# One-hot matrices laid out by four tokens in place of by two, in a one-core transformer layer with product-key experts

## The chip, the cores and the metric

The kernel runs on one NeuronCore of one Trainium2 chip, as one launch. The metric is the time of the launch on the device in microseconds (us). The comparison before and after is made between medians of several runs.

## What is computed

One layer on 1024 tokens of width 1024, in float32: a gated mixer with a short convolution, then a feed-forward part in which each token takes 16 experts for each of 8 heads out of 16,384 single-neuron experts. The expert part is what matters here:

```python
s1, i1 = lax.top_k(s[:, :, 0], PEER_TOPK)
s2, i2 = lax.top_k(s[:, :, 1], PEER_TOPK)
cand_s = (s1[..., :, None] + s2[..., None, :]).reshape(t, PEER_HEADS, PEER_TOPK * PEER_TOPK)
cand_i = (i1[..., :, None] * PEER_N_KEYS + i2[..., None, :]).reshape(t, PEER_HEADS, PEER_TOPK * PEER_TOPK)
top_s, sel = lax.top_k(cand_s, PEER_TOPK)
idx = jnp.take_along_axis(cand_i, sel, axis=-1)
gate = jax.nn.softmax(top_s, axis=-1).astype(xb.dtype)
u = jnp.take(expert_u, idx, axis=0)
act = jax.nn.gelu(jnp.einsum('thkd,td->thk', u, xb))
v = jnp.take(expert_v, idx, axis=0)
return jnp.einsum('thk,thkd->td', gate * act, v)
```

An expert's number is `i1 * 128 + i2`. Each token so chooses 128 pairs (i1, i2), each with a gate.

## The kernel before

**Two halves.** The tokens are split: A holds 3 blocks of 128 tokens, B holds 5 (640 tokens). For A the experts' rows are gathered one slot at a time by indirect DMA (GpSimd issues them at L734), and VectorE takes dot products (L1127) and adds weighted rows (L1136). For B the kernel computes the product of all 640 tokens with every expert on TensorE and masks it with a dense matrix of gates. Float32 matrix products are made of three float16 ones (high times high, high times low, low times high: L1706, L1707, L1708).

**The order of the work** is one list of units that all engines walk. Each unit is a weight tile of 128 by 2048 that SyncE loads into `stage`, and that ScalarE and VectorE turn into a high and a low float16 part (`make_hi`, L741, and `make_lo`, L1031). After the front part come 64 E units (B times the experts' first matrices), and then 64 W units (times the second ones). An E unit fills four PSUM tiles `psU`, each with 24 matmuls of 320 columns; ScalarE evacuates each tile into `R`, and stores the unit to `a_dram` by a DMA that it issues itself (L978).

**The spread.** Twenty of the E units (40 to 59, `E_SPREAD` and `N_SPREAD`) do a second job between those matmuls: they build the dense gates of B's tokens. For one token the matrix G[i1, i2] (128 by 128) is the product of two one-hot matrices that have the token's 128 choices in the partitions: column k of the first is 1 where i1 = k, column k of the second holds the gate where i2 = k. The gate is split in a high and a low float16 part, so a token takes two matmuls of 128 by 128 by 128, added up in PSUM. Tokens go four at a time: group q has tokens 4q to 4q+3, there are 160 groups, and eight belong to a unit.

- `indices_out` (ScalarE): six transposed tiles of indices and gates go from PSUM into `keys_t16` (float16, both key numbers) and `g_t`.
- `idx_t` (VectorE, once): the gates' high and low parts into `gates16` (L1474, L1476), and a row of the numbers 0 to 127 repeated once for each token into `iota_k2` (L1477).
- `onehot_keys(q)` (VectorE, L1485): one comparison of 1024 float16 elements for a group of four tokens makes the one-hot columns of both keys in `oh_keys`. From the fifth group on it waits for the matmuls of group q-4, since `oh_keys` and `oh_gate` are rings of four.
- `onehot_gate(q)` (VectorE, L1492): one multiplication of 1024 elements makes `oh_gate` with the high and the low gate.
- `spread(r, s)` (TensorE, L1896): twice in each of a unit's four `psU` tiles, behind the third and the seventh of its eight steps of three matmuls, a burst of eight matmuls into one `psX` tile. The stationary operand is a slice of `oh_keys`, the moving one a slice of `oh_gate`; both take the 128 keys of one token, so they step over the tokens that lie between.
- `spread_out` (ScalarE, L741 `Z<-psX`): copies the `psX` tile (four tokens, 512 columns) into `gbuf`, and after eight of them issues a store of the unit to `g_dram` (L974), in the same queue as the store to `a_dram`. `psX` is a ring of four, too.

In the spread units VectorE also has one `make_lo` and the rows of A (two u rows and two v rows a unit); its order is written out in the loop over the units. In `Z` lie `keys_t16`, `gates16`, `oh_keys` and `oh_gate`; the trace calls all of them `Z`.

**The layout before.** `oh_keys` and `oh_gate` are `[ring, n, c, k, t]` with n = 2 pairs of tokens, c = 2 (key one and key two, or high and low gate), k = 128 keys and t = 2 tokens. The matmul's slice fixes n, c and t, and steps through k: one float16 element in two, 4 bytes apart.

Of the kernel before, what the change touches and what calls it, by code (L numbers as in the profile page):

```python
# [15 lines left out]
P = 128  # L16
# [275 lines left out]
def trunk_layer(nc, x, c_row, w_cond, b_col, w_front, ln_g, ln_b, w_spat, b_spat, conv_w,  # L292
                ln1_g, ln1_b, keys_t, u_units, v_units, u_rows, v_rows, ln2_g, ln2_b, out):
    with ExitStack() as ctx:
# [6 lines left out]
        def v3(ap, a):  # L301
            return ap.rearrange("p (a b) -> p a b", a=a)
# [32 lines left out]
        def zone(at, n, dt=F32):  # L335
            z = Z[:, at:at + n]
            return z.bitcast(dt) if dt != F32 else z
# [87 lines left out]
        row_at += [R1[:, 1024 * i:1024 * (i + 1)] for i in range(5)]  # L425
        row_at += [zone(5120, 1024)]
        a_ring = v3(R1[:, :], 4)

        keys_t16 = zone(15300, 640, F16).rearrange("p (n c t) -> p n c t", c=2, t=2)
        gates16 = zone(15940, 640, F16).rearrange("p (n c t) -> p n c t", c=2, t=2)  # L430
        g_t = zone(16580, 640)
        iota_k2 = v3(zone(17220, 128, F16), P)
        gbuf = [zone(4096 * i, 4096).rearrange("p (k t) -> p k t", t=32) for i in range(2)]

        oh_keys = zone(8192, 4 * 512, F16).rearrange("p (r n c k t) -> p r n c k t", r=4, n=2, c=2, t=2)
        oh_gate = zone(10240, 4 * 512, F16).rearrange("p (r n c k t) -> p r n c k t", r=4, n=2, c=2, t=2)

        A_t = [v3(zone(2560 * i, 2560), 4) for i in range(2)]
# [299 lines left out]
        def _(act):  # L739
            def activation(dst, src, func=ACT.Copy, scale=1.0):  # L740
                return nc.scalar.activation(dst, src, func, scale=scale)  # L741
# [74 lines left out]
            def indices_out(lo, hi):  # L816

                for i in range(lo, hi):
                    kind, (first, last) = i // 2, SPLIT["B"][i % 2]
                    a = X_IDX + i  # L820
                    n, at = (last - first) * P, slice(first * P, last * P)
                    wait_x(act, a)
                    if kind < 2:
                        pairs = slice(first * P // 2, last * P // 2)
                        activation(keys_t16[:, pairs, kind, :], psX[a % 4][:, 0:n].rearrange("p (n t) -> p n t", t=2)
                                   ).then_inc(x_free[a % 4], 1)
                    else:
                        activation(g_t[:, at], psX[a % 4][:, 0:n], ACT.Copy, GS).then_inc(x_free[a % 4], 1)

# [185 lines left out]
        def _(dve):  # L1015
# [453 lines left out]
            def idx_t():  # L1469
                for i in range(4):  # L1470
                    a = X_IDX + 5 - i
                    dve.wait_ge(x_free[a % 4], a // 4 + 1)
                by_pair = g_t.rearrange("p (n t) -> p n t", t=2)
                step(V.tensor_copy(gates16[:, :, 0, :], by_pair))  # L1474
                settle()
                step(V.tensor_tensor(gates16[:, :, 1, :], by_pair, gates16[:, :, 0, :], ALU.subtract))  # L1476
                step(V.tensor_copy(iota_k2, iota_i[:, :].unsqueeze(2).to_broadcast([P, P, 2])))  # L1477
                settle()

            def onehot_keys(q):  # L1480

                if q >= 4:
                    dve.wait_ge(x_ready, X_G + q - 3)
                at = keys_t16[:, 2 * q:2 * q + 2, :, :].rearrange("p n c t -> p (n c) t").unsqueeze(2).to_broadcast([P, 4, P, 2])
                V.tensor_tensor(oh_keys[:, q % 4].rearrange("p n c k t -> p (n c) k t"),  # L1485
                                iota_k2.unsqueeze(1).to_broadcast([P, 4, P, 2]), at, ALU.is_equal).then_inc(oh_keys_ready, 1)

            def onehot_gate(q):
                dve.wait_ge(oh_keys_ready, q + 1)
                at = gates16[:, 2 * q:2 * q + 2, :, :].unsqueeze(3).to_broadcast([P, 2, 2, P, 2])  # L1490
                both = oh_keys[:, q % 4, :, 1:2, :, :].to_broadcast([P, 2, 2, P, 2])
                V.tensor_tensor(oh_gate[:, q % 4], both, at, ALU.mult).then_inc(oh_ready, 1)  # L1492

            def product(g):
                dve.wait_ge(a_in[g % 2], 16 * (g // 2 + 1))
# [200 lines left out]
        def _(pe):  # L1696
# [139 lines left out]
            for n, (x, kind, u) in enumerate(UNITS):  # L1836
                if kind == "W":
                    break
                hl = (h_hi[x], h_lo[x])
                if (x, kind, u) == ("A", "M", 13):  # L1840
                    pe.wait_ge(mod_ready, 1)
                    ps = x_tile(X_MOD)
                    nc.tensor.transpose(ps[:, 0:P], modc[:, :], ident[:, :]).then_inc(x_ready, 1)
                if (x, kind, u) in H_AT:
                    name, lo, hi = H_AT[x, kind, u]
                    pe.wait_ge(norm_ready, 3 if name == "HB" else 4)
                    transposes(name, lo, hi)
                if (x, kind, u) == ("B", "V", 0):
                    pe.wait_ge(h_split, 3 * KD)
                if (x, kind, u) == ("A", "Q", 0):  # L1850
                    pe.wait_ge(h_split, 4 * KD)
                if kind == "U" and u == 0:
                    pe.wait_ge(norm_ready, 3 if x == "A" else 5)
                    pe.wait_ge(mask_ready, 1 + (x == "B"))
                    mix(x, 0, 4)
                if kind == "M":
                    if u == 0:
                        pe.wait_ge(evC_free, EVC[x] + 4)
                    if u == 2:
                        pe.wait_ge(evA_free, EVA[x] + 7)  # L1860
                        pe.wait_ge(evB_free, EVB[x] + 10)
                    feature_unit(n, (yb[x], hl, ya[x], hl)[u % 4])
                elif (x, kind) == ("B", "O"):
                    if u == 0:
                        for b in range(DB):
                            if b == 0:
                                o_first(x, [(n + c, T_O + c, 0) for c in range(4)])
                                continue
                            for c in range(4):
                                token_tile(n + c, T_O + 4 * b + c, b, mg[x])  # L1870
                                if b == 3 and c % 2:
                                    pe.wait_ge(norm_ready, 5 + 2)
                                    transposes("H2B", 2 * c - 2, 2 * c + 2)
                elif (x, kind) == ("B", "Q") and u < 2:
                    if u == 0:
                        first_heads(n)
                    else:
                        q_scores("B", n - 1, 0)
                elif (x, kind, u) == ("A", "O", 0):
                    o_first(x, [(n, T_OF[n] + b, b) for b in range(SB)])  # L1880
                elif kind == "U" and u < 2:
                    feature_unit(n, hl, mix_between(x, u))
                elif kind in "VO":
                    wait_w(n)
                    for b in range(NBLK[x]):
                        token_tile(n, T_OF[n] + b, b, hl if kind == "V" else mg[x])
                elif kind == "E" and E_SPREAD <= u < E_SPREAD + N_SPREAD:
                    def spread(r, s):
                        if s not in (2, 6):
                            return  # L1890
                        q = 8 * (u - E_SPREAD) + 2 * r + (s == 6)
                        pe.wait_ge(oh_ready, q + 1)
                        ps = x_tile(X_G + q)
                        for t in range(4):
                            for c in range(2):
                                ins = mm(ps[:, t * P:(t + 1) * P], oh_keys[:, q % 4, t // 2, 0, :, t % 2],  # L1896
                                         oh_gate[:, q % 4, t // 2, c, :, t % 2],
                                         start=(c == 0), stop=(c == 1))
                        ins.then_inc(x_ready, 1)
                    feature_unit(n, hl, spread)  # L1900
                elif (x, kind, u) == ("B", "E", E_SPREAD - 1):
                    def gates_between(r, s):
                        if (r, s) == (1, 2):
                            pe.wait_ge(gate_ready, 2)
                            index_tiles(4, 6)
                    feature_unit(n, hl, gates_between)
                else:
                    feature_unit(n, hl)
                if UNITS[n - 1][1] == "Q" and UNITS[n - 1] != ("B", "Q", 0):
                    q_scores(UNITS[n - 1][0], n - 1, UNITS[n - 1][2])  # L1910
                if (x, kind, u) == ("B", "E", E_SPREAD - 2):
                    pe.wait_ge(s_shift, 2)
                    index_tiles(0, 4)
# [85 lines left out]
```

## Time and profile before

| | us |
|---|---|
| median of 3 runs | 2959.52 |
| lowest and highest | 2949.57 and 2973.87 |
| the profiled execution's own time | 2973.87 |
| its span in the profile | 2972.1 |

The profile is of the run that took longest of the three, 14.35 us above the median. The span is what the trace's rows add up to; 1.8 us of the execution's own time lie outside it. In rows of the trace "PE" is TensorE's matmuls, "PEld" its weight loads, DVE is VectorE, ACT ScalarE, POOL GpSimd; `ACTq` is a DMA that ScalarE issues. A timeline row that ends in "x8" merges eight instructions in a row, from the start of the first to the end of the last.

### The profile page before, as it was taken

The numbers are of one execution on the slowest core, as the hardware profiler recorded it, in microseconds if no ns is written. First come the engines' busy times: TensorE is split into PE (matmuls) and PEld (weight loads), VectorE is DVE, ScalarE is ACT, GpSimd is POOL, SyncE is SP. The second block draws the span as 40 slices with busy tenths as digits, with TensorE's granted clock in tenths as the row PEclk, the third lists the DMA queues.
The fourth block names the chain that finished last, engine by engine and source line by source line (L and its number), as shares of the span: only waits on it lengthen the run. The fifth ranks groups of instructions, "written<-read, shape, count | busy, mean of one in ns | idle before, by whom it ended". The sixth has DMA issues, their size and how long they took to land.

```text
span 2972.1 us, 47374 instructions
## 1 busy us (share of the span) xinstructions
PE 2842.2 (96%) x19184; PEld 1846.0 (62%) x19184; DVE 2515.2 (85%) x4708; ACT 885.1 (30%) x1321; POOL 1009.5 (34%) x778
## 2 busy tenths in 40 slices
PE   4999999998999898999999999999999999999998
PEld 3666686776677776777777676777544444444443
DVE  6786556987887779999999998998699999999877
ACT  3333432221111332332323343444222222222223
POOL 0000000002775025555444522222365556555410
PEclk9999999999999999999999999999999999999999
DMA  8899653433999357998888899999999999999973
GB/s 330 331 348 368 223 192 128 142 122 142 389 392 379 141 204 282 353 329 327 327 324 293 335 327 304 314 317 324 351 414 414 405 399 409 396 412 400 361 260 137
DMA packets 266235, 917.54 MB, mean 309 GB/s; under 512 B 20464, under 2 KB 102432, under 8 KB 222752
## 3 DMA queue, kind: packets, MB, share of 16 engines
q1 hardware_dynamic: 63968, 427.91, 37.3%
q0 software_dynamic: 110592, 402.70, 36.4%
q10 hardware_dynamic: 91456, 83.89, 8.4%
q8 instruction: 152, 2.49, 0.3%
q14 instruction: 67, 0.55, 0.1%
HBM read 771.79 MB, written 142.63 MB: 308 GB/s over the span
## 4 chain that ended last, share of the span: by engine, by line
PE 70%; issue 11%; DMA 6%; DVE 5%; ACTq 3%; ACT 2%; POOL 2%; SPq 0%; DVEq 0%; POOLq 0%
PE psU L1706 17%; PE psU L1707 17%; PE psU L1708 17%; PE psX L1706 5%; PE psX L1707 5%; PE psX L1708 5%; DMA stage<-in_w_front 3%; ACTq L978 3%; PE psX L1896 2%; DMA rows<-in_v_rows,idx_sp 1%; ACT w L741 1%; DVE w L1031 1%; POOL rows L734 1%; DMA stage<-in_u_units 1%; POOL stage L734 0%
## 5 line engine op out<-in xcount | busy, mean ns | idle before, releaser
L1706 PE MATMUL psU<-hB,w 128*128 128x320 f16 (+2 forms) x3104 | 932.7, 301 | 33.1 <-ACT Z L741 10.8
L1707 PE MATMUL psU<-hB,w 128*128 128x320 f16 (+2 forms) x3104 | 932.7, 301 | 0.0
L1708 PE MATMUL psU<-hB,w 128*128 128x320 f16 (+2 forms) x3104 | 931.9, 301 | 0.0
L1031 DVE SCALAR_TENSOR_TENSOR w<-stage,w 128x2048 f16<-128x2048 f32 x176 | 402.7, 2289 | 127.6 <-ACT w L741 127.6
L741 ACT ACTIVATE w<-stage 128x2048 f16<-128x2048 f32 x176 | 335.8, 1908 | 493.4 <-PE psX L1708 351.4
L1706 PEld LDWEIGHTS psU<-hB,w 128*128 128x128 f16 x3104 | 306.7, 99 | 147.1 <-issue 29.2
L734 POOL DMA_INDIRECT rows<-in_u_rows,idx_sp x200 | 265.7, 1328 | 383.0 <-DVE rows L1127 247.2
L1708 PEld LDWEIGHTS psU<-hB,w 128*128 128x128 f16 x3104 | 306.8, 99 | 119.8
L1707 PEld LDWEIGHTS psU<-hB,w 128*128 128x128 f16 x3104 | 306.6, 99 | 112.4
L734 POOL DMA_INDIRECT rows<-in_v_rows,idx_sp x205 | 257.9, 1258 | 286.4 <-DVE rows L1127 188.2
L1706 PE MATMUL psX<-w,Z 128*128 128x512 f16 x768 | 291.7, 380 | 3.1 <-DVE Z L1627 2.9
L1707 PE MATMUL psX<-w,Z 128*128 128x512 f16 x768 | 291.8, 380 | 0.0
L1708 PE MATMUL psX<-w,Z 128*128 128x512 f16 x768 | 291.8, 380 | 0.0
L1706 PE MATMUL psU<-w,Z 128*128 128x512 f16 (+1 forms) x768 | 265.9, 346 | 9.8 <-DVE Z L1102 4.3
L1136 DVE SCALAR_TENSOR_TENSOR acc_sp<-rows,weight_sp,acc_sp 128x1024 f32<-128x1024 f32 x205 | 258.3, 1292 | 17.0 <-DMA rows<-in_v_rows,idx_sp 13.2
L1707 PE MATMUL psU<-w,Z 128*128 128x512 f16 (+1 forms) x768 | 265.9, 346 | 0.0
L1708 PE MATMUL psU<-w,Z 128*128 128x512 f16 (+1 forms) x768 | 265.8, 346 | 0.0
L741 ACT ACTIVATE R<-psU 128x320 f32<-128x320 f32 (+1 forms) x296 | 127.0, 432 | 435.3 <-PE psU L1708 435.1
L1127 DVE SCALAR_TENSOR_TENSOR rows<-rows,h_sp 128x1024 f32<-128x1024 f32 x200 | 239.6, 1221 | 16.4 <-DMA rows<-in_u_rows,idx_sp 15.1
L741 ACT ACTIVATE Z<-psU 128x320 f32<-128x320 f32 (+3 forms) x228 | 98.8, 447 | 455.6 <-PE psU L1708 414.6
L1706 PE MATMUL psU<-Z,w 128*128 128x384 f16 (+1 forms) x640 | 206.4, 322 | 0.6 <-ACT Z L741 0.6
L1707 PE MATMUL psU<-Z,w 128*128 128x384 f16 (+1 forms) x640 | 206.3, 322 | 0.0
(262 smaller groups left out, 4440.3 us busy)
## 6 DMA issues: line engine op xcount, KB each, us to landing
stage<-in_u_units SPq DMA_DIRECT2D x64, 1024.0 KB, 9.0
stage<-in_v_units SPq DMA_DIRECT2D x64, 1024.0 KB, 8.0
stage<-in_w_front SPq DMA_DIRECT2D x48, 1024.0 KB, 8.5
hl_dram<-w SPq DMA_DIRECT2D x48, 1024.0 KB, 6.2
w<-hl_dram SPq DMA_DIRECT2D x48, 1024.0 KB, 7.3
a_dram<-R ACTq DMA_DIRECT2D x64, 640.0 KB, 9.3
g_dram<-Z ACTq DMA_DIRECT2D x20, 2048.0 KB, 16.2
Z<-a_dram SPq DMA_DIRECT2D x32, 1280.0 KB, 11.7
```

What stands on the lines that cost most here:

```text
L734: pool.indirect_dma_start(row_at[r], None, u_rows if table == "u" else v_rows, bass.IndirectOffsetOnAxis(ap=idx_sp[:, slot:slot + 1], axis ...
L741: return nc.scalar.activation(dst, src, func, scale=scale)
L978: act.dma_start(a_dram[u // 2, :, 2 * (u % 2):2 * (u % 2) + 2, :], v3(a_ring[:, u % 4, :], 2)).then_inc(a_stored[u % 4], 16)
L1031: V.scalar_tensor_tensor(w[:, n % NW, 1, :], stage[:, v % 2, :], WS, w[:, n % NW, 0, :], ALU.mult, ALU.subtract).then_inc(lo_done, 1)
L1127: V.scalar_tensor_tensor(row_at[r], row_at[r], 1.0, h2_sp[:, slot % SB, :], ALU.mult, ALU.mult, accum_out=dots[:, c % 8, j:j + 1]).then_in ...
L1136: V.scalar_tensor_tensor(dst, row_at[r], weight_sp[:, slot:slot + 1], dst, ALU.mult, ALU.add).then_inc(row_used, 1)
L1706: mm(ps, lhs[0](k), rhs[0](k), start=start and s == 0, stop=False)
L1707: mm(ps, lhs[0](k), rhs[1](k), start=False, stop=False)
L1708: last = mm(ps, lhs[1](k), rhs[0](k), start=False, stop=stop and s == n - 1)
L1896: ins = mm(ps[:, t * P:(t + 1) * P], oh_keys[:, q % 4, t // 2, 0, :, t % 2], oh_gate[:, q % 4, t // 2, c, :, t % 2], start=(c == 0), stop= ...
```

## The change

The arrays of the spread get another order of dimensions. Four tokens lie side by side (t = 4) where before two did (t = 2), and the dimension n of pairs goes away: `oh_keys` and `oh_gate` become `[ring, c, k, t]`. `keys_t16` and `gates16` become two plain rows of 640 tokens (`[c, token]`), where before key one and key two of a pair lay in turn. `iota_k2` with each number twice becomes `iota_k4` with each number four times. The matmul's slices now fix c and t, and step through k one element in four, 8 bytes apart. The rings keep their sizes. Each engine has the same instructions in the same order, with the same shapes; only `iota_k4` is twice as long (512 elements for 256), and the waits and semaphores are the same.

```diff
@@ -425,15 +425,13 @@
         row_at += [R1[:, 1024 * i:1024 * (i + 1)] for i in range(5)]
         row_at += [zone(5120, 1024)]
         a_ring = v3(R1[:, :], 4)
-
-        keys_t16 = zone(15300, 640, F16).rearrange("p (n c t) -> p n c t", c=2, t=2)
-        gates16 = zone(15940, 640, F16).rearrange("p (n c t) -> p n c t", c=2, t=2)
+        keys_t16 = v3(zone(15300, 640, F16), 2)
+        gates16 = v3(zone(15940, 640, F16), 2)
         g_t = zone(16580, 640)
-        iota_k2 = v3(zone(17220, 128, F16), P)
+        iota_k4 = v3(zone(17220, 256, F16), P)
         gbuf = [zone(4096 * i, 4096).rearrange("p (k t) -> p k t", t=32) for i in range(2)]
-
-        oh_keys = zone(8192, 4 * 512, F16).rearrange("p (r n c k t) -> p r n c k t", r=4, n=2, c=2, t=2)
-        oh_gate = zone(10240, 4 * 512, F16).rearrange("p (r n c k t) -> p r n c k t", r=4, n=2, c=2, t=2)
+        oh_keys = zone(8192, 4 * 512, F16).rearrange("p (r c k t) -> p r c k t", r=4, c=2, t=4)
+        oh_gate = zone(10240, 4 * 512, F16).rearrange("p (r c k t) -> p r c k t", r=4, c=2, t=4)
 
 
         A_t = [v3(zone(2560 * i, 2560), 4) for i in range(2)]
@@ -821,9 +819,7 @@
                     n, at = (last - first) * P, slice(first * P, last * P)
                     wait_x(act, a)
                     if kind < 2:
-                        pairs = slice(first * P // 2, last * P // 2)
-                        activation(keys_t16[:, pairs, kind, :], psX[a % 4][:, 0:n].rearrange("p (n t) -> p n t", t=2)
-                                   ).then_inc(x_free[a % 4], 1)
+                        activation(keys_t16[:, kind, at], psX[a % 4][:, 0:n]).then_inc(x_free[a % 4], 1)
                     else:
                         activation(g_t[:, at], psX[a % 4][:, 0:n], ACT.Copy, GS).then_inc(x_free[a % 4], 1)
 
@@ -1470,26 +1466,25 @@
                 for i in range(4):
                     a = X_IDX + 5 - i
                     dve.wait_ge(x_free[a % 4], a // 4 + 1)
-                by_pair = g_t.rearrange("p (n t) -> p n t", t=2)
-                step(V.tensor_copy(gates16[:, :, 0, :], by_pair))
-                settle()
-                step(V.tensor_tensor(gates16[:, :, 1, :], by_pair, gates16[:, :, 0, :], ALU.subtract))
-                step(V.tensor_copy(iota_k2, iota_i[:, :].unsqueeze(2).to_broadcast([P, P, 2])))
+                step(V.tensor_copy(gates16[:, 0, :], g_t))
+                settle()
+                step(V.tensor_tensor(gates16[:, 1, :], g_t, gates16[:, 0, :], ALU.subtract))
+                step(V.tensor_copy(iota_k4, iota_i[:, :].unsqueeze(2).to_broadcast([P, P, 4])))
                 settle()
 
             def onehot_keys(q):
 
                 if q >= 4:
                     dve.wait_ge(x_ready, X_G + q - 3)
-                at = keys_t16[:, 2 * q:2 * q + 2, :, :].rearrange("p n c t -> p (n c) t").unsqueeze(2).to_broadcast([P, 4, P, 2])
-                V.tensor_tensor(oh_keys[:, q % 4].rearrange("p n c k t -> p (n c) k t"),
-                                iota_k2.unsqueeze(1).to_broadcast([P, 4, P, 2]), at, ALU.is_equal).then_inc(oh_keys_ready, 1)
+                at = keys_t16[:, :, 4 * q:4 * q + 4].unsqueeze(2).to_broadcast([P, 2, P, 4])
+                V.tensor_tensor(oh_keys[:, q % 4, :, :, :], iota_k4.unsqueeze(1).to_broadcast([P, 2, P, 4]), at,
+                                ALU.is_equal).then_inc(oh_keys_ready, 1)
 
             def onehot_gate(q):
                 dve.wait_ge(oh_keys_ready, q + 1)
-                at = gates16[:, 2 * q:2 * q + 2, :, :].unsqueeze(3).to_broadcast([P, 2, 2, P, 2])
-                both = oh_keys[:, q % 4, :, 1:2, :, :].to_broadcast([P, 2, 2, P, 2])
-                V.tensor_tensor(oh_gate[:, q % 4], both, at, ALU.mult).then_inc(oh_ready, 1)
+                at = gates16[:, :, 4 * q:4 * q + 4].unsqueeze(2).to_broadcast([P, 2, P, 4])
+                both = oh_keys[:, q % 4, 1:2, :, :].to_broadcast([P, 2, P, 4])
+                V.tensor_tensor(oh_gate[:, q % 4, :, :, :], both, at, ALU.mult).then_inc(oh_ready, 1)
 
             def product(g):
                 dve.wait_ge(a_in[g % 2], 16 * (g // 2 + 1))
@@ -1893,8 +1888,7 @@
                         ps = x_tile(X_G + q)
                         for t in range(4):
                             for c in range(2):
-                                ins = mm(ps[:, t * P:(t + 1) * P], oh_keys[:, q % 4, t // 2, 0, :, t % 2],
-                                         oh_gate[:, q % 4, t // 2, c, :, t % 2],
+                                ins = mm(ps[:, t * P:(t + 1) * P], oh_keys[:, q % 4, 0, :, t], oh_gate[:, q % 4, c, :, t],
                                          start=(c == 0), stop=(c == 1))
                         ins.then_inc(x_ready, 1)
                     feature_unit(n, hl, spread)
```

## Rows read from the trace of the kernel before

**Rows 1.** The page: span, then busy time, share and instructions of each engine.
```profile
span 2972.1 us, 47374 instructions
...
PE 2842.2 (96%) x19184; PEld 1846.0 (62%) x19184; DVE 2515.2 (85%) x4708; ACT 885.1 (30%) x1321; POOL 1009.5 (34%) x778
```

**Rows 2.** The page, part 4: the chain that ended last, shares by line.
```profile
PE psU L1706 17%; PE psU L1707 17%; PE psU L1708 17%; PE psX L1706 5%; PE psX L1707 5%; PE psX L1708 5%; DMA stage<-in_w_front 3%; ACTq L978 3%; PE psX L1896 2%; DMA rows<-in_v_rows,idx_sp 1%; ACT w L741 1%; DVE w L1031 1%; POOL rows L734 1%; DMA stage<-in_u_units 1%; POOL stage L734 0%
```

**Rows 3.** Busy time by stretch: the twenty spread units.
```profile
core 0: us, PE busy (x) PEld busy (x) DVE busy (x) ACT busy (x) POOL busy (x), PEclk, DMA share, GB/s
1698.00:2075.00 377.00, 350.10 (x3196) 267.89 (x3197) 341.97 (x480) 151.11 (x279) 99.75 (x87) 0.95 0.94 314
```

**Rows 4.** Timeline of PE, one burst at full clock and the next: start, us, what.
```profile
1711.60 0.62 PE L1896 MATMUL psX<-Z 128*128 128x128 f16 x8
1712.06 0.30 PE L1706 MATMUL psU<-hB,w 128*128 128x320 f16 x1
...
1713.69 0.62 PE L1896 MATMUL psX<-Z 128*128 128x128 f16 x8
```

**Rows 5.** Groups by shape, PE, whole span: matmuls of 128 float16 columns.
```profile
L1896 PE MATMUL psX<-Z 128*128 128x128 f16 x1280 | 103.1, 223 | 28.9 <-ACT Z L741 25.2 <-DVE Z L1492 3.6
...
L1708 PE MATMUL psU<-hB,w 128*128 128x128 f16 x32 | 5.4, 219 | 0.0
```

**Rows 6.** Groups by shape, weight loads, 1698 to 2075 us.
```profile
L1896 PEld LDWEIGHTS psX<-Z 128*128 128x128 f16 x1280 | 88.8, 99 | 44.0 <-DVE Z L1492 23.1 <-issue 8.8
L1707 PEld LDWEIGHTS psU<-hB,w 128*128 128x128 f16 x639 | 63.9, 100 | 20.0
```

**Rows 7.** Timeline of ACT at the ends of spread units, stores and what follows.
```profile
1717.14 0.38 ACTq L974 DMA_DIRECT2D g_dram<-Z  x1
...
1717.56 11.21 ACTq L978 DMA_DIRECT2D a_dram<-R  x1
1728.82 0.20 ACT L741 ACTIVATE dots<-dots 128x2 f32<-128x2 f32 x1 [9.66 <-DVE acc_sp L1136]
...
1737.29 0.38 ACTq L974 DMA_DIRECT2D g_dram<-Z  x1
...
1754.00 0.38 ACTq L974 DMA_DIRECT2D g_dram<-Z  x1
```

**Rows 8.** By line, the g_dram store: count, durations in ns, first and last start.
```profile
L974 ACTq DMA_DIRECT2D g_dram<-Z x20: 377/377/379, 1717.1 to 2075.2; - x20
```

**Rows 9.** Timeline of PE, the wait behind that store.
```profile
1729.66 0.62 PE L1896 MATMUL psX<-Z 128*128 128x128 f16 x8 [3.27 <-ACT Z L741]
```

**Rows 10.** Groups by shape, 1690 to 2085 us: what else the change touches.
```profile
L1492 DVE TENSOR_TENSOR Z<-Z 128x1024 f16<-128x1024 f16 x160 | 110.2, 689 | 2.8
L1485 DVE TENSOR_TENSOR Z<-Z 128x1024 f16<-128x1024 f16 x160 | 109.7, 686 | 24.3 <-PE psX L1896 24.3
...
L741 ACT ACTIVATE Z<-psX 128x512 f32<-128x512 f32 x160 | 92.3, 606 | 98.3 <-PE psX L1896 98.3
...
L1477 DVE CAST Z<-iota_i 128x256 f16<-128x256 int32 x1 | 0.3, 287 | 0.0
```

**Rows 11.** By line, gates(): ns min/median/max; slices of 12-byte pitch, then contiguous.
```profile
L1452 DVE TENSOR_TENSOR gate_sp<-gate_sp,acc_sp x1: 680/680/680, 716.0 to 716.0; 128x384 f32<-128x384 f32 x1
L1452 DVE TENSOR_TENSOR Z<-Z x1: 824/824/824, 1673.3 to 1673.3; 128x640 f32<-128x640 f32 x1
```

**Rows 12.** Groups by shape, DVE, whole span: three plain references.
```profile
L1420 DVE TENSOR_TENSOR acc_sp<-acc_sp,iota_jk 128x768 f16<-128x768 f16 x16 | 8.9, 557 | 0.6
...
L1286 DVE TENSOR_TENSOR Z<-Z 128x1280 f32<-128x1280 f32 x4 | 6.0, 1491 | 0.1
...
L1428 DVE TENSOR_TENSOR acc_sp<-acc_sp 128x768 f16<-128x768 f16 x2 | 1.9, 958 | 0.1
```

**Rows 13.** Timeline of PE, a burst at the lower clock.
```profile
1808.38 1.06 PE L1896 MATMUL psX<-Z 128*128 128x128 f16 x8
1809.24 0.47 PE L1706 MATMUL psU<-hB,w 128*128 128x320 f16 x1
```

## The prediction

> **What bounds the kernel now.** I read the page first, then the chain, then the stretch of the twenty spread units. On the page TensorE is busy for 96% of the span [rows 1], and the chain that ended last is mostly its matmuls: the three lines of the split products have 66% between them, and the bursts of the spread, L1896, 2% [rows 2]. So what is added to TensorE's row of work at one place comes out at the end, nearly one to one, unless it fills a gap that is there already. The change touches one stretch, from 1698 to 2075 us, 377 us long. In it TensorE is busy for 350 us and VectorE for 342 us, at a granted clock of 0.95 [rows 3]. So the two are close, and I have to ask which one sets the pace.
>
> The timeline answers. At full clock a burst of eight starts at 1711.60, the split products go on at 1712.06, and the next burst starts at 1713.69 [rows 4]. That is 0.46 us for eight matmuls (57.5 ns each) and 2.09 us from burst to burst. A unit has eight bursts: 16.7 us, which is just the distance of two stores in a unit without a stall, 1737.29 to 1754.00 [rows 7]. Twenty such units would take 160 x 2.09 = 334 us. The stretch takes 43 us more. Of these, 29 us are idle time ahead of the bursts, 25.2 of them put down to ScalarE [rows 5]. The rest is mainly the lower level of the clock (1.2 GHz for 2.4), which follows some of these gaps: there a burst takes 0.86 us, from 1808.38 to 1809.24, 107 ns a matmul [rows 13].
>
> What stops ScalarE is to be seen at the end of a unit. It issues the store to g_dram at 1717.14, and the store to a_dram right behind it holds its queue for 11.2 us, so that it copies no PSUM tile until that store is out at 1728.8 [rows 7]. TensorE fills its ring of four psX tiles, and waits 3.27 us until 1729.66 [rows 9]. That unit is 20.15 us long where an undisturbed one is 16.71. Over the stretch the 20 stores lie from 1717.1 to 2075.2 us [rows 8]: 358.1 us for 19 distances, 40.6 us more than 19 x 16.71.
>
> **The change part by part.**
>
> *VectorE, 320 operations.* They keep 1024 elements, and take 686 and 689 ns [rows 10]. A plain float32 operation costs (1491 - 824) / 640 = 1.042 ns an element and 157 ns fixed [rows 11, 12]. The one-hot operations so cost (686 - 157) / 1024 = 0.52 ns an element, two a cycle. The comparison L1420 whose innermost runs are of 16 elements has (557 - 157) / 768 = 0.52 ns as well [rows 12]. Runs of four lie between runs of two and of sixteen, which are equally fast, so I take 0. The bad end is L1428 in its form with an innermost step of 0: 958 ns for 768, 1.04 ns an element [rows 12], which would be 320 x 1024 x 0.52 ns = 172 us. A gain is left out, since no two-operand row is quicker than two a cycle.
>
> *TensorE's bursts, 1280 matmuls and as many weight loads.* This is the term that decides, and no row has an operand at a pitch of 8 bytes. What rows show: at 4 bytes the matmul record has 223 ns on average, low-clock ones among them, and 219 ns where operands are contiguous [rows 5]; loads have 99 and 100 ns [rows 6]. So the pitch of 4 bytes is free. The lower end of the cost at 8 bytes is therefore 0, and the matmul stays at 57.5 ns. 
> Here a page of the Trainium skill speaks against this. Advanced Engine Details and Errata, section SBUF Cachelines, has lines of 16 bytes, and full speed with two hits on a line; a pitch of 8 bytes still has two. By it the term is 0. Vector Engine (DVE) Microarchitecture Reference, section 5.2, says that a port keeps its full rate only while elements come in runs of at least two adjacent 4-byte words. The row with the 12-byte pitch agrees with that. By it, carried over to TensorE, there is a cost.
>
> *The sum of the stretch.* A burst goes from 0.46 to 8 x 112 = 0.90 us, the distance to 2.53, and 160 of them take 404 us. VectorE's 342 us lie beneath that, and it waits for its ring more often than the 24.3 us of now [rows 10]. The gaps shrink. In the unit that I followed TensorE comes to the tile it must wait for 9.25 us after the store's issue (12.52 - 3.27), which is 4.4 bursts. Each is 0.44 us later, so it comes 1.9 us later, and 1.4 of 3.27 us stay. At that rate 19 of the 43 us are left. The stores' queue also gets 3.5 us more a unit to drain, which takes more of it away. So between 0 and 22 us are left; I take 10. Sum: 404 + 10 = 414 us for 377, so **+37 us**. The ends are 160 x 2.486 + 0 = 398 (+21) and 160 x 2.56 + 22 = 432 (+55).
>
> *The rest.* iota_k4 has 256 elements more than the 287 ns operation [rows 10]: 0.13 to 0.27 us, once, ahead of the first burst. The four ScalarE copies into keys_t16 and the cast into gates16 change from runs of two to contiguous rows, each once; I set them at 0, within 1 us either way. The copies out of psX keep their form, 606 ns [rows 10].
>
> The profiled execution took 2973.9 us, so it would become 3010.9. Its run was the longest of three; on the median of 2959.5 the same +37 us gives **2996.5 us**. 1% is 30 us, about what a measurement of this kernel can tell from no change.
>
> **The rivals.**
>
> *The pitch of 8 bytes is free as well.* Then nothing that TensorE or VectorE does changes, all waits stay, and the time is 2959.5 us. For it: 4 bytes cost nothing, and the rate of 8.9 bytes a ns may be one column a cycle and no limit at all. ScalarE also reads psX with 512 bytes between successive elements, and takes 606 ns for 512, no sign of a penalty [rows 10], though that is PSUM. The rule of two hits in Advanced Engine Details and Errata (the Trainium skill) makes the same forecast. Against it stands the strided row of gates(), which loses 123 of 557 ns. This is the rival on the other side: not slower.
>
> *Loads and matmuls no longer overlap.* If both read at the slow rate and take turns, a matmul takes up to 2 x 112 = 224 ns. Midway, at 160 ns, a burst is 1.28 us and the stretch 160 x 2.91 = 466 us: +89 us with no gaps left, about 3050 us. It decides from the point where a load is longer than the matmul ahead of it. Against it: at both levels of the clock the loads are hidden now.
>
> *VectorE loses its two elements a cycle.* It then has 342 + 172 = 514 us of work in the stretch and is the bound, +137 us, about 3097 us. Only an operand with an innermost step of 0 does that in the trace, and none has it here.
>
> **How the numbers follow.** The forecast has 0.58, a free pitch 0.32, lost overlap 0.06, a slower VectorE 0.02, and 0.02 is for something that makes it faster by over 1%. Of the forecast's own range, 21 to 55 us, I put 0.72 above 30 us: 0.42 slower, 0.16 within 1%. A free pitch is 0.31 within and 0.01 faster by scatter. Slower: 0.42 + 0.06 + 0.02 = 0.50. Same: 0.16 + 0.31 = 0.47. Faster: 0.03. The range takes in the free pitch with the lowest run of now, 2950, and goes up to 3040, which leaves out lost overlap and most of the rest. The forecast's own range is 2980 to 3015.
>
> **What would show it.** Right: in the timeline of PE a burst at full clock takes 0.86 to 0.93 us in place of 0.46, two stores to g_dram lie about 20 us apart, the stretch is near 414 us, VectorE's operations keep 686 and 689 ns, and its idle time ahead of L1485 grows well over 24 us. The idle time ahead of L1896 falls from 29 us. Wrong: bursts stay at 0.46 us (the free pitch), or they pass 1.2 us (lost overlap), or L1485 takes over 1 us. If bursts are longer and the total is not, TensorE had more cover than the 43 us of gaps let me see.

## The result and the profile after

| | before | after |
|---|---|---|
| median, us | 2955.64 (4 runs, 2949.57 to 2973.87) | 3008.59 (4 runs, 3007.05 to 3011.53) |
| ratio | | 1.0174, 95% interval 1.0152 to 1.0195 |
| span of the profiled execution, us | 2972.1 | 3008.3 |

The change makes the kernel slower by 53 us, 1.7%. The median of before is 2955.64 us with a fourth run added, where the prediction had 2959.5 from three. The two profiled executions differ by only 36 us in their spans. Both numbers matter below.

The timeline of PE in the changed kernel, a burst of the spread, the split product that follows, and the next burst. Columns as in [rows 4], to which it answers:

```profile
1714.18 1.11 PE L1891 MATMUL psX<-Z 128*128 128x128 f16 x8
1715.11 0.32 PE L1701 MATMUL psU<-hB,w 128*128 128x320 f16 x1
...
1716.76 1.10 PE L1891 MATMUL psX<-Z 128*128 128x128 f16 x8
```

The burst takes 1715.11 - 1714.18 = 0.93 us where it took 0.46, so 116 ns a matmul for 57.5, and the distance of two bursts is 2.58 us for 2.09. The read from the start of one instruction to the start of the next is what counts; the record itself, 1.11 us, has the tail of the last matmul in it.

The groups by shape of the changed kernel, 1690 to 2135 us, answer to [rows 5, 10]:

```profile
L1891 PE MATMUL psX<-Z 128*128 128x128 f16 x1280 | 176.6, 295 | 5.4 <-DVE Z L1487 5.4
L1891 PEld LDWEIGHTS psX<-Z 128*128 128x128 f16 x1280 | 145.9, 116 | 16.7 <-DVE Z L1487 5.7
L1480 DVE TENSOR_TENSOR Z<-Z 128x1024 f16<-128x1024 f16 x160 | 110.2, 689 | 47.7 <-PE psX L1891 45.1
L1487 DVE TENSOR_TENSOR Z<-Z 128x1024 f16<-128x1024 f16 x160 | 110.2, 689 | 2.8
```

VectorE's one-hot operations keep their 689 ns. Its idle time ahead of L1480 went from 24.3 to 47.7 us: it now waits for the ring of one-hot tiles, which TensorE gives back late. The idle time of TensorE ahead of the bursts went from 28.9 to 5.4 us, and ScalarE's part of it is gone. The record of the matmul grew from 223 to 295 ns, and that of the weight load from 99 to 116.

By line, the g_dram stores of the changed kernel (to be held against [rows 8]), then the stretch by window, and two stores in a row from the timeline of ACT, as in [rows 7]:

```profile
L970 ACTq DMA_DIRECT2D g_dram<-Z x20: 377/377/379, 1721.2 to 2112.6; - x20
```

```profile
core 0: us, PE busy (x) PEld busy (x) DVE busy (x) ACT busy (x) POOL busy (x), PEclk, DMA share, GB/s
1698.00:2115.00 417.00, 415.46 (x3215) 341.05 (x3216) 349.84 (x482) 155.66 (x279) 99.98 (x87) 0.99 0.87 287
```

```profile
1741.76 0.38 ACTq L970 DMA_DIRECT2D g_dram<-Z  x1
1742.18 5.54 ACTq L974 DMA_DIRECT2D a_dram<-R  x1
...
1762.35 0.38 ACTq L970 DMA_DIRECT2D g_dram<-Z  x1
```

The 19 distances between stores add up to 391.4 us, 33.3 us more than in the first profile of before. The first store comes 4 us later as well (1721.2 for 1717.1), so the stretch up to the last store grows by 37.4 us. A unit is 20.59 us long, and 19 x 20.59 = 391.2: after the first one there is no unit with a gap to speak of. The issue of the a_dram store still takes 5.54 us, but TensorE doesn't wait for it any more. The granted clock is 0.99 for 0.95: with the gaps, the time at the lower clock is all but gone too. So in the profiles the change is what was expected, and TensorE sets the pace alone. What is open: where the other 17 us of the step in the medians come from, and which operand of the matmul is the slow one.

### The profile page after: what moved, and what is told of

Read it like the earlier page. It is cut to its first block and busy times, and to the rows that moved or that the text cites. A ratio compares the mean times of both kernels' runs of the same rounds, so it can differ in the third digit from the quotient of the medians.

```text
span 3008.3 us, 47374 instructions
## 1 busy us (share of the span) xinstructions
PE 2899.3 (96%) x19184; PEld 1915.4 (64%) x19184; DVE 2522.6 (84%) x4708; ACT 887.4 (29%) x1321; POOL 1007.0 (33%) x778
## 5 line engine op out<-in xcount | busy, mean ns | idle before, releaser
L1701 PE MATMUL psU<-hB,w 128*128 128x320 f16 (+2 forms) x3104 | 930.2, 300 | 36.2 <-ACT Z L739 12.0
```

Of the source, the lines that this page charges most:

```text
L1701: mm(ps, lhs[0](k), rhs[0](k), start=start and s == 0, stop=False)
```

## The experiments

**Which operand: the moving one alone.** The kernel before, with the gates' one-hot matrix laid out by four tokens.

```diff
-oh_gate = zone(10240, 4 * 512, F16).rearrange("p (r n c k t) -> p r n c k t", r=4, n=2, c=2, t=2)
+oh_gate = zone(10240, 4 * 512, F16).rearrange("p (r c k n t) -> p r n c k t", r=4, n=2, c=2, t=2)
```

> The kernel before with oh_gate alone laid out by four tokens: the moving operand has a pitch of 8 bytes, the stationary one (oh_keys) keeps 4. If each operand's stream has its own limit of about 8.9 bytes a ns, the moving one alone makes the matmul 115 ns: a burst at full clock takes 0.93 us as in the changed kernel, two bursts lie 2.57 us apart, and the time is that of the changed kernel, 3005 to 3010 us. Rival one, the two streams share one limit (4 + 4 bytes in 57.5 ns now): 12 bytes take 86 ns, a burst 0.69 us, the distance 2.33 us, about 2970 us. Rival two, only the stationary operand counts: 0.46 us and the time of before, 2955 us.

Measured: 3008.49 us, ratio to before 1.0177 (1.0136 to 1.0219). Its timeline of PE, a burst and what follows:

```profile
1903.00 1.09 PE L1896 MATMUL psX<-Z 128*128 128x128 f16 x8
1903.91 0.32 PE L1706 MATMUL psU<-hB,w 128*128 128x320 f16 x1
```

The burst is 0.91 us, and the time is that of the changed kernel. The moving operand alone accounts for the whole change. The shared limit falls (0.69 us was its forecast), and so does the rival by which only the stationary operand counts. VectorE's L1492 writes runs of two here, 8 bytes apart, and keeps its time (691 ns), so it is out as a cause:

```profile
L1492 DVE TENSOR_TENSOR Z<-Z 128x1024 f16<-128x1024 f16 x160 | 110.5, 691 | 2.8
```

**The stationary operand alone.** The changed kernel, with the gates' matrix back at two tokens.

```diff
-oh_gate = zone(10240, 4 * 512, F16).rearrange("p (r c k t) -> p r c k t", r=4, c=2, t=4)
+oh_gate = zone(10240, 4 * 512, F16).rearrange("p (r n c k t) -> p r c k n t", r=4, n=2, c=2, t=2)
...
+                def pairs(ap):
+                    return ap.rearrange("p c k (n t) -> p c k n t", t=2)
+                V.tensor_tensor(oh_gate[:, q % 4], pairs(both), pairs(at), ALU.mult).then_inc(oh_ready, 1)
```

> The changed kernel with oh_gate back at two tokens: the stationary operand has a pitch of 8 bytes, the moving one 4. VectorE's L1487 writes runs of two elements and may take somewhat longer than 689 ns. If each stream has its own limit, the weight load takes 115 ns, no matmul can start sooner than its load, and a burst takes 0.93 us again: 3005 to 3010 us. Rival one, a shared limit: 0.69 us a burst, about 2970 us. Rival two, only the moving operand counts, since loads have room beside the matmuls: 0.46 us, about 2955 us.

Measured: 2985.97 us, ratio 1.0106 (1.0065 to 1.0147). The total is none of the three that were expected, but the burst is that of the second rival. The timeline of PE, the groups by shape (1690 to 2120 us), two rows of VectorE's timeline and the g_dram stores by line say why:

```profile
1904.06 0.64 PE L1893 MATMUL psX<-Z 128*128 128x128 f16 x8
1904.53 0.30 PE L1703 MATMUL psU<-hB,w 128*128 128x320 f16 x1
```

```profile
L1489 DVE TENSOR_TENSOR Z<-Z 128x1024 f16<-128x1024 f16 x160 | 169.6, 1060 | 2.8
L1480 DVE TENSOR_TENSOR Z<-Z 128x1024 f16<-128x1024 f16 x160 | 108.9, 680 | 0.0
...
L1893 PE MATMUL psX<-Z 128*128 128x128 f16 x1280 | 104.9, 224 | 41.6 <-DVE Z L1489 41.6
L1893 PEld LDWEIGHTS psX<-Z 128*128 128x128 f16 x1280 | 86.0, 115 | 71.6 <-DVE Z L1489 67.8
```

```profile
1804.15 1.05 DVE L1489 TENSOR_TENSOR Z<-Z 128x1024 f16<-128x1024 f16 x1
1805.04 0.68 DVE L1480 TENSOR_TENSOR Z<-Z 128x1024 f16<-128x1024 f16 x1
```

```profile
L970 ACTq DMA_DIRECT2D g_dram<-Z x20: 377/377/379, 1712.5 to 2082.0; - x20
```

The burst is 0.47 us, as before: the pitch of 8 bytes of the stationary operand costs the burst nothing, though its load's record grows to 115 ns. The 30 us come from VectorE, by an edit that was meant to be neutral. Its output now jumps to the other pair's tile, 1 KB away, after every two elements, and the multiplication's record grows to 1060 ns for 689. Records of VectorE overlap, so its price is read from start to start: the next operation starts 0.89 us behind this one, and 0.60 us behind it in the kernel before. Eight times 0.29 us are 2.3 us a unit. VectorE has no idle time ahead of L1480, and a unit is 369.5 / 19 = 19.45 us long, 2.3 us more than the 17.12 us that VectorE alone needs (the last experiment shows this number). TensorE waits 41.6 us for it ahead of the bursts. This run so measures the stationary operand by its burst alone; its total says nothing of it.

**The price by itself, for twenty pairs of pitches.**

```diff
-ins = mm(ps[:, t * P:(t + 1) * P], oh_keys[:, q % 4, t // 2, 0, :, t % 2],
-         oh_gate[:, q % 4, t // 2, c, :, t % 2],
+ins = mm(ps[:, t * P:(t + 1) * P], still[:, at0:at0 + pl * P:pl],
+         still[:, 4096 + at0:4096 + at0 + pm * P:pm],
```

> A measurement of the disputed cost by itself. The matmuls of the spread read slices of hB (which nothing writes there) in place of the one-hot matrices, so the dense gates and half B of the result are left out; each of the twenty spread units has another pair of pitches for stationary and moving operand, in float16 elements: (1,1), (2,2), (1,3), (3,1), (3,3), (1,4), (4,1), (4,4), (1,6), (6,1), (1,8), (8,1), (8,8), (1,16), (16,1), (1,32), (32,1), (2,4), (4,2), (1,1). If SBUF is read at 8.9 bytes walked a ns without an end, a matmul takes 57.5 ns at pitches 1 and 2, 86 at 3, 115 at 4, 173 at 6, 230 at 8, 460 at 16, 920 at 32. If the limit is one line of 16 bytes each 1.8 ns, it is the same up to 8 elements, and stays at 230 ns for 16 and 32. If the limit is half rate wherever less than two elements lie in 8 bytes, it is 57.5 at 3 elements or 107, and 107 to 115 from 4 on, at 8 and 32 as well. Loads and moving operands are told apart by the pairs with a 1.

The total (3008.71 us, one run) mixes the twenty pairs and says nothing by itself. Measured, from the timeline of PE: the time from the start of a burst to the start of the next split product, over eight, in stretches at full clock. Stationary pitch 1 unless given, in elements of 2 bytes:

| moving pitch, elements | bytes | ns a matmul | 16-byte lines in 128 columns | ns a line |
|---|---|---|---|---|
| 1 | 2 | 56 | 16 | |
| 2 (stationary 2) | 4 | 57.5 | 32 | 1.80 |
| 3 | 6 | 87.5 | 48 | 1.82 |
| 4 | 8 | 114 | 64 | 1.78 |
| 6 | 12 | 169 | 96 | 1.76 |
| 8 | 16 | 225 | 128 | 1.76 |
| 16 | 32 | 229 | 128 | 1.79 |
| 32 | 64 | 215 | 128 | 1.68 |

With the moving operand contiguous, and the stationary one at 3, 4, 6, 8, 16 and 32 elements, a matmul took 56, 55, 56, 61, 62 and 65 ns at most. Stationary 4 and moving 2 took 59; stationary 8 and moving 8 took 230. Rows of the timeline of this kernel, for moving 3, moving 4, stationary 4, moving 8, stationary 8, moving 16 and moving 32, in this order:

```profile
1737.78 0.86 PE L1902 MATMUL psX<-hB 128*128 128x128 f16 x8
1738.48 0.30 PE L1708 MATMUL psU<-hB,w 128*128 128x320 f16 x1
...
1795.28 1.09 PE L1902 MATMUL psX<-hB 128*128 128x128 f16 x8
1796.19 0.32 PE L1708 MATMUL psU<-hB,w 128*128 128x320 f16 x1
...
1815.25 0.61 PE L1902 MATMUL psX<-hB 128*128 128x128 f16 x8
1815.69 0.30 PE L1708 MATMUL psU<-hB,w 128*128 128x320 f16 x1
...
1894.40 1.98 PE L1902 MATMUL psX<-hB 128*128 128x128 f16 x8
1896.20 0.32 PE L1708 MATMUL psU<-hB,w 128*128 128x320 f16 x1
...
1920.65 0.65 PE L1902 MATMUL psX<-hB 128*128 128x128 f16 x8
1921.14 0.30 PE L1708 MATMUL psU<-hB,w 128*128 128x320 f16 x1
...
1966.89 2.02 PE L1902 MATMUL psX<-hB 128*128 128x128 f16 x8
1968.73 0.32 PE L1708 MATMUL psU<-hB,w 128*128 128x320 f16 x1
...
2011.68 1.90 PE L1902 MATMUL psX<-hB 128*128 128x128 f16 x8
2013.40 0.32 PE L1708 MATMUL psU<-hB,w 128*128 128x320 f16 x1
```

The second of the three forms fits: for the moving operand the price goes by lines of 16 bytes, one each 1.7 to 1.8 ns, and stops growing once each element has a line of its own. The form without an end falls at 16 elements (229 ns and not 460), and the half-rate form falls at 3 elements (87.5 ns, neither 57.5 nor 107) and at 8. At a pitch of 4 bytes the moving operand stands exactly at the limit: 32 lines by 1.8 ns are 57.5 ns, and its 128 columns at full clock take 56 when they are contiguous.

**Before, once more.** No edit; a second profile of the same kernel.

> The kernel before, unchanged, for a second profile. The measured step is 53 us and the two profiled executions differ by 36 us in their spans, while the burst's part (160 bursts by 0.47 us less the gaps that vanished) is as forecast. Theory: the first profile of before was of a run with more stalls of ScalarE's queue than the median run; a second one with a time near 2955 us has its stores to g_dram over about 340 to 350 us in place of 358, and idle time ahead of the bursts well under 29 us. Rival: the stretch has the same 358 us, and the difference lies elsewhere in the kernel.

Measured: 2952.2 us in one run. By line, its g_dram stores; then the groups by shape, 1690 to 2120 us:

```profile
L974 ACTq DMA_DIRECT2D g_dram<-Z x20: 377/377/379, 1716.9 to 2052.5; - x20
```

```profile
L1485 DVE TENSOR_TENSOR Z<-Z 128x1024 f16<-128x1024 f16 x160 | 109.7, 686 | 4.9 <-PE psX L1896 4.9
L1896 PE MATMUL psX<-Z 128*128 128x128 f16 x1280 | 100.3, 220 | 17.3 <-ACT Z L741 10.7 <-DVE Z L1492 6.5
```

The 19 distances add up to 335.6 us, against 358.1 [rows 8]. Those 22.5 us cover the 21.7 by which the spans differ (2950.4 and 2972.1). The wait for ScalarE is 10.7 us for 25.2 [rows 5]. So the stalls of the stretch vary from run to run, and the profile that the prediction read had a good many more of them than this one, whose time of 2952.2 us is near the median. Held against this second profile, the changed kernel's distances are 391.4 - 335.6 = 55.8 us longer, and its span 57.9 us; the medians differ by 53.

**The stall taken away, in both kernels.** The two stores of a spread unit change places.

```diff
+                    act.wait_ge(tile_free, t + 4)
+                    act.dma_start(a_dram[u // 2, :, 2 * (u % 2):2 * (u % 2) + 2, :], v3(a_ring[:, u % 4, :], 2)
+                                  ).then_inc(a_stored[u % 4], 16)
                     if E_SPREAD <= u < E_SPREAD + N_SPREAD:
...
-                    act.wait_ge(tile_free, t + 4)
-                    act.dma_start(a_dram[u // 2, :, 2 * (u % 2):2 * (u % 2) + 2, :], v3(a_ring[:, u % 4, :], 2)
-                                  ).then_inc(a_stored[u % 4], 16)
```

> The kernel before with the two stores of a spread unit in the other order: a_dram first, g_dram behind it. Theory: the gaps ahead of the bursts come from ScalarE being held in the issue of the a_dram store behind the large g_dram store; with a unit's time between the g_dram store and the next a_dram store nothing is held, a_dram issues take 0.33 us, the idle time put down to ScalarE falls from 10.7 (second profile) or 25.2 us (first) to about 0, and the 19 distances between stores go to about 320 to 330 us from 335.6 or 358. The time falls by 8 to 20 us, to 2936 to 2948. Rival: the gaps come from VectorE, which has 342 us of work in the stretch, or the stall only moves to another issue; then the time stays at 2950 to 2960 us.

> The changed kernel with the same exchange of the two stores. Theory: in the changed kernel the stall of ScalarE (5.4 to 8.1 us in each unit) ends before TensorE comes to the psX tile that it would need, so taking it away changes nothing: 3006 to 3011 us, bursts 0.93 us, stores 20.6 us apart. Against e4 the step is then 60 to 72 us, the full price of 160 bursts by 0.47 us (75 us) less what VectorE's own waits hid. Rival: the stall still costs in the changed kernel, and the time falls by over 5 us.

Measured for the kernel before with the exchange of the two stores: 2944.86 us (12 runs, 2941.19 to 2948.04), ratio 0.9969 (0.9952 to 0.9986). For the changed kernel with it: 3008.45 us (5 runs), ratio to before 1.0190 (1.0167 to 1.0213). The stores to g_dram by line, of the kernel before and then of the changed one, both with the exchange; then, of the first of the two, the groups by shape (1690 to 2120 us) and the stretch by window:

```profile
L977 ACTq DMA_DIRECT2D g_dram<-Z x20: 377/377/1343, 1718.1 to 2043.4; - x20
...
L973 ACTq DMA_DIRECT2D g_dram<-Z x20: 377/377/1222, 1720.2 to 2111.4; - x20
```

```profile
L1485 DVE TENSOR_TENSOR Z<-Z 128x1024 f16<-128x1024 f16 x160 | 109.6, 685 | 0.0
L1896 PE MATMUL psX<-Z 128*128 128x128 f16 x1280 | 100.4, 219 | 7.5 <-DVE Z L1492 4.9
```

```profile
1698.00:2050.00 352.00, 347.14 (x3251) 263.72 (x3252) 345.24 (x488) 159.14 (x282) 101.54 (x88) 1.00 1.01 342
```

In the kernel before, the waits for ScalarE are gone from the bursts, the distances add up to 325.3 us, and the scatter of the runs is down to 7 us. What sets the pace then is VectorE, with 345 us of work in 352 us and no idle time ahead of L1485: a unit is 325.3 / 19 = 17.12 us long, where TensorE alone would need 16.71. In the changed kernel the exchange alters nothing (3008.45 for 3008.59), as expected: its distances still add up to 391.2 us, and the stall had ended before TensorE came to it. The step between the two is 63.6 us, of a full price of 160 x 0.47 = 75 us. Of the other 11 us about 8 lay beneath VectorE's work, the 325.3 - 19 x 16.71 us by which VectorE already held the kernel before; where the rest went isn't shown. The kernel before with this exchange is the fastest version here, 0.3% under before.

## Why the prediction was right, and where it missed

**The change of TensorE's rate: right, a limit of reading SBUF as supposed.** Forecast 112 ns a matmul and 0.90 us a burst; measured 116 ns and 0.93 us. The end of 115 to 116 ns that came out of "8.9 bytes a ns" was the better number; 112 lay between it and the lower end, the half rate of 107. As a law it was only half right: the limit is one of lines, 16 bytes each 1.8 ns, which is the same number up to a pitch of 16 bytes. The row of gates() fits with the same figure: 12 bytes each 1.36 ns are 1.81 ns a line [rows 11, 12]. That VectorE's rate could be carried over to TensorE was a guess, and in part luck: one row of VectorE agrees, and no run varies VectorE's pitch.

**The free pitch: fell.** The rule of two hits on a line (the Trainium skill, Advanced Engine Details and Errata, SBUF Cachelines) was the rival's support. Here the trace disagrees, and the measurement decides: with two hits the moving operand loses half its rate at full clock (114 ns), with two and two thirds it takes 87.5 ns, and with four it is free (57.5 ns). The stationary operand hardly minds: 61 to 65 ns where each element has its own line. The rule of adjacent 4-byte words (the Trainium skill, Vector Engine (DVE) Microarchitecture Reference, section 5.2), carried over to TensorE, gave the right sign: a pitch of 4 bytes touches neighbouring words and is free (57.5 ns), one of 8 bytes skips every second word and is slow (114 ns). What decides between it and the lines is the growth beyond: no words are adjacent at 8 bytes nor at 16, and yet the matmul goes from 114 to 225 ns.

**The loads: half wrong.** "The loads would be as slow and stay hidden": they stayed hidden, in bursts of both kinds, but they are not as slow. Their record grows by 17 ns. With the stationary operand alone at 8 bytes, eight loads and eight matmuls go through in 0.47 us, 59 ns a pair, and at 64 bytes in 0.52 us at most, where the moving operand's rate would make one load 64 x 1.8 = 115 and 128 x 1.8 = 230 ns. The moving operand's limit doesn't hold for the loads. Lost overlap did not happen.

**VectorE: right.** 689 ns for 686 and 689, and 47.7 us of idle time for 24.3 ahead of the comparison. The longer iota_k4 and the changed copies were set at next to nothing; ahead of the bursts, up to 1698 us, both profiles have VectorE busy for 1379 us, so nothing speaks against that.

**The sum of the stretch: right against the profile that it was made from, by two errors that cancel.** Forecast +37 us; the stretch up to the last store grew by 37.4 and the span by 36.2. The bursts were 5 us longer than taken (160 x 0.03), and the gaps shrank not to 10 us but to one wait of 5.4 us, for VectorE and not for ScalarE, at the first burst, with none after it.

**The step to the median: wrong.** "On the median of 2959.5 the same +37 us gives 2996.5 us" took the gaps of the profiled run for those of the median run. Their number belongs to the run and not to the kernel: 358.1 us in the one profile, 335.6 in the other. The changed kernel swallows all of them whatever their number, so against a run with fewer gaps it is slower by more. The note that the profiled run was the longest of three stood in the prediction, and its 14 us belonged in the forecast: 37 + 14 = 51 us, for the 53 measured. The step of +37 us was 16 us too small. The time of 2996.5 us missed 3008.6 by only 12, as the median of before came down by 4. It lies within the range of 2950 to 3040, and within the forecast's own range of 2980 to 3015; slower by over 1% had the largest chance, 0.50, over 0.47 for no change. That is a narrow lead.

## What to carry to other kernels

Ask of each strided operand how many 16-byte lines it walks over, and at what rate. Where no row has the pitch itself, a strided row of another engine gives an estimate: here 1.8 ns a line priced TensorE's new slice within 1%, though one such agreement doesn't make it a rule. For float16 matmuls of 128 columns, give the stride to the stationary operand, where it was nearly free up to 64 bytes, and keep the moving one at 4 bytes or less. And when a change fills gaps that vary from run to run, price it against the gaps of a median run: a kernel that waits on a DMA queue in one run and not in the next loses by such a change more than its slowest run shows.

## What the runs showed of the hardware that was not expected

- The stationary operand at a pitch of 8 bytes makes the record of the weight load longer (115 ns, for 99 in [rows 6]) and the burst no longer (0.47 us).
- VectorE's two-byte multiplication writes runs of two elements at a pitch of 8 bytes at full speed (691 ns), but takes 1060 ns when successive runs of two go to places 1 KB apart. An estimate by the prediction's fixed 157 ns: (1060 - 157) / 512 = 1.76 ns for each run of two, about the price of one new line for TensorE. Whether it is the same limit isn't tested.
- A store of 640 KB right behind the 2 MB store to g_dram, on one queue, holds ScalarE for 5.7 to 12.2 us in the kernel before; issued ahead of it, it took 0.33 us in the spread units. In the changed kernel the issue behind the large store took 5.3 to 8.1 us. Why it is shorter there is open: longer distances between the large stores go with shorter holds, but the first unit of before, with no large store in front, was held for 11.2 us.
